# The output projection of token-block pairs by seven Strassen products in place of eight

**Trace summary.** One profiled execution on the slowest core, in us unless ns is written; L12 is line 12 of the kernel. 1 busy time (PEld: TensorE's weight loads), 2 busy tenths in 40 slices (PEclk: granted clock), 3 DMA queues, 4 the chain that ended last, 5 costly groups with the idle time before them and its releaser, 6 DMA issues.

```text
span 206.9 us, 2749 instructions; the slowest of 8 cores (205.0 to 206.9 us)
## 1 busy us (share of the span) xinstructions
PE 198.7 (96%) x1010; PEld 166.8 (81%) x1010; DVE 144.7 (70%) x250; ACT 116.2 (56%) x218; POOL 46.5 (22%) x44
## 2 busy tenths in 40 slices
PE   7899999999999999999999999999999999999970
PEld 6599888988888878888888888788888788888860
DVE  0678398999988998697599979849624835452423
ACT  4368374738999459935995774395305561411120
POOL 1003000005900900402039926666000000000000
PEclk9999999999999999999999999999999999999996
DMA  5999798296050860000852205891058202323203
GB/s 107 272 286 295 232 306 286 55 276 207 2 105 6 218 182 0 0 3 13 209 183 51 55 2 104 204 235 68 0 78 226 101 3 101 101 101 105 101 0 101
DMA packets 14428, 25.78 MB, mean 125 GB/s; under 512 B 1408, under 2 KB 4544, under 8 KB 14416
## 3 DMA queue, kind: packets, MB, share of 16 engines
q1 hardware_dynamic: 13840, 24.55, 42.9%
q0 software_dynamic: 288, 0.60, 1.7%
q10 hardware_dynamic: 288, 0.46, 0.7%
HBM read 22.99 MB, written 2.62 MB: 124 GB/s over the span
## 4 chain that ended last, share of the span: by engine, by line
PE 93%; DMA 3%; DVE 1%; SPq 0%; issue 0%; ACT 0%; DVEq 0%
PE wide L447 21%; PE proj_a L447 21%; PE proj_b L447 21%; PE wide L511 6%; PE wide L575 4%; PE pv L613 4%; PE pv L514 3%; DMA wq_raw<-in_w_in 3%; PE proj_a L511 2%; PE wide L514 2%; PE wide L491 2%; PE wide L441 2%; PE pv L447 1%; PE pv L441 1%; PE pv L495 1%; PE wide L495 1%
## 5 line engine op out<-in xcount | busy, mean ns | idle before, releaser
L447 PE MATMUL wide<-ring,yt 128*128 128x512 f32 (+1 forms) x216 | 44.7, 367 | 0.0
L447 PEld LDWEIGHTS wide<-ring,yt 128*128 128x128 f32 x216 | 37.2, 189 | 6.8 <-DVE ring L1035 0.3
L447 PE MATMUL proj_b<-ring,xt 128*128 128x512 f32 x144 | 35.6, 394 | 0.0
L1035 DVE TENSOR_TENSOR ring<-ring_raw,ring 128x1024 fp32r<-128x1024 f32 x24 | 29.8, 1260 | 8.1 <-ACT ring L698 7.9
L447 PE MATMUL proj_a<-ring,xt 128*128 128x512 f32 x144 | 35.2, 393 | 0.0
L447 PEld LDWEIGHTS proj_a<-ring,xt 128*128 128x128 f32 x144 | 26.6, 188 | 5.4
L447 PEld LDWEIGHTS proj_b<-ring,xt 128*128 128x128 f32 x144 | 26.5, 188 | 5.3
L698 ACT ACTIVATE ring<-ring_raw 128x1024 fp32r<-128x1024 f32 x24 | 24.4, 1051 | 7.9 <-DMA ring_raw<-in_w_out 7.8
L372 POOL TENSOR_SCALAR_AFFINE_SELECT probs_t<-probs_t 128x512 fp32r<-128x512 f32 x16 | 14.6, 931 | 38.5 <-ACT probs_t L698 35.1
L839 ACT ACTIVATE squares_out<-wide 128x512 f32<-128x512 f32 (+1 forms) x9 | 4.9, 548 | 27.1 <-PE wide L447 27.1
L511 PE MATMUL wide<-xt,wq 128*128 128x512 f32 x54 | 15.3, 392 | 0.0
(11 more groups left out here) (155 smaller groups left out, 338.9 us busy)
## 6 DMA issues: line engine op xcount, KB each, us to landing
ring_raw<-in_w_in SPq DMA_DIRECT2D x16, 512.0 KB, 7.2
ring_raw<-in_w_out SPq DMA_DIRECT2D x8, 512.0 KB, 6.4
wq_raw<-in_w_in SPq DMA_DIRECT2D x6, 384.0 KB, 11.7
xt_raw<-in_x_turned SPq DMA_DIRECT2D x7, 320.0 KB, 9.0
xs<-in_x_rows SPq DMA_DIRECT2D x4, 512.0 KB, 5.4
out<-xs SPq DMA_DIRECT2D x7, 256.0 KB, 2.7
wq_raw<-in_w_in SPq DMA_DIRECT2D x6, 128.0 KB, 6.3
ws_raw<-in_w_spatial SPq DMA_DIRECT2D x1, 512.0 KB, 15.2
```

The lines of the kernel that those rows point to most:

```text
L447: ins = pe.matmul(target, stationary(part), moving(w), start=(first and part == 0 and w == 0), stop=(last and part == 1))
L1035: dve.tensor_tensor(ring_part(ring, g, i, 1), ring_part(ring_raw, g, i, 1), ring_part(ring, g, i, 0).bitcast(F32), ALU.subtract).then_inc( ...
```

**Starting point.**

- device time, median of 3 runs: 208.43 us (208.15 to 208.77)
- span of the profiled execution, slowest core: 206.9 us
- spans of the 8 cores: 205.0 to 206.9 us
- TensorE busy, matmuls: 198.7 us (96%)
- VectorE busy: 144.7 us (70%)
- ScalarE busy: 116.2 us (56%)
- GpSimd busy: 46.5 us (22%)
- chain that ended last, TensorE's share: 93%

**Task.**

```python
def hybrid_layer(x, pre_g, w_in, ln_g, ln_b, w_s, b_s, sinks, rel_bias, w_out, post_g):
    h = rms_norm(x, pre_g)
    proj = h @ w_in                                   # 1024 -> 2816
    a_uv, a_z, q, k, v, b_z = jnp.split(proj, splits, axis=-1)
    a_uv = jax.nn.gelu(a_uv)
    u, vv = jnp.split(a_uv, 2, axis=-1)
    y_a = chunked_spatial_gating(u, vv, ln_g, ln_b, w_s, b_s) * jax.nn.silu(a_z)     # 512 wide
    y_b = sliding_window_sink_attention(q, k, v, sinks, rel_bias) * jax.nn.silu(b_z) # 512 wide
    y = jnp.concatenate([y_a, y_b], axis=-1) @ w_out  # (tokens x 1024) @ (1024 x 1024)
    return x + rms_norm(y, post_g)
```

**Patch.** For each pair of blocks (a, b) = (0, 1), (2, 3), the product of a 2x2 arrangement of quarters (block by attention or gated half of the 1024 inner columns) with the 2x2 quarters of w_out is formed by the seven products of Strassen's method in Winograd's form. Product j of pair p has a factor (128 tokens x 512 inner columns: a quarter, or a sum of quarters) and a weight (512 x 512), in 4 k tiles x 3 matmuls of 512 columns. The last product (2, 1) is cut in two halves of 256 columns. Weights 1, 2 and 3 are quarters as they are; 4, 5, 6 and 7 are differences, of which GpSimd forms 7, 6 and 4 and VectorE forms 5. All seven are split into high and low: seven in place of four quarters, two instructions of 128x1024 for each part. GpSimd also forms the low part of weight 3, two factors of the second pair, and four low parts of factors. The products accumulate in PSUM or are summed by VectorE (`sum_steps`, `sum_sums`, `sum_late`, `sum_y`) between products. Blocks are finished in the order 1, 0, 3, 2. The weights are loaded as four quarters of 1 MB.

```diff
+        first_banks = [wide[:, 0, :], wide[:, 3, :]]
+        step_banks = [wide[:, 1, :], proj_a[:, :]]
+        sum_banks = [wide[:, 2, :], proj_b[:, :]]
+        late_bank = wide[:, 0, :]
...
+        PRODUCTS = [(1, 0), (1, 1), (2, 0), (7, 0), (6, 0), (4, 0), (5, 0), (7, 1), (3, 0), (6, 1), (3, 1), (5, 1),
+                    (4, 1), (2, 1)]
+        W_QUARTERS = {(r, c): wo_rows[:, KH * (2 - r):KH * (3 - r), HALF * (c - 1):HALF * c]
+                      for r in (1, 2) for c in (1, 2)}
+        w11_raw, w12_raw, w22_raw, w21_raw = wo_raw[:, 6], wo_raw[:, 7], wo_raw[:, 4], wo_21_raw
+        w_sums = {7: wo_step_raw, 5: wo_raw[:, 5], 6: wo_raw[:, 7], 4: wo_raw[:, 2]}
+        w_unsplit = {1: w11_raw, 2: w21_raw, 3: w22_raw, **w_sums}
+        w_hi = {1: wo_11_hi, 2: wo_21_hi, 3: wo_late[:, 1], 4: wo_late[:, 0], 5: wo[:, 3], 6: wo[:, 1], 7: wo[:, 0]}
+        w_lo = {1: wo[:, 6], 2: wo_21_lo, 3: wo[:, 4], 4: wo[:, 2], 5: wo[:, 5], 6: wo[:, 7], 7: wo_step_lo}
+
+        HI_ORDER = ((1, 0), (1, 1), (2, 0), (7, 0), (4, 0), (6, 0), (5, 0), (3, 0), (7, 1), (2, 1), (4, 1), (6, 1),
+                    (3, 1), (5, 1))
+        LO_ORDER = ((1, 0), (1, 1), (2, 0), (7, 0), (4, 0), (6, 0), (5, 0), (3, 0), (2, 1), (4, 1))
+        LO_POOL = ((7, 1), (6, 1), (3, 1), (5, 1))
+        SUM_ORDER = ((7, 0), (5, 0), (6, 0), (3, 0), (5, 1), (3, 1))
+        SUM_POOL = ((7, 1), (6, 1))
+
+        W_SUM_ORDER = (7, 6, 4)
+        W_HI_ORDER = (1, 2, 7, 6, 5, 4, 3)
+        W_LO_ORDER = (1, 2, 7, 6, 5, 4)
...
+        def factor(j, p, part):
+
+            place = nth(j, p) % FACTORS
+            return (factor_0, factor_1)[place][:, part] if place < 2 else factors[:, place - 2, part]
...
+        def wait_place(engine, j, p):
+            if nth(j, p) >= FACTORS:
+                engine.wait_ge(multiplied, nth(j, p) - FACTORS + 1)
...
+        PIECES = [(0, 0, HALF, (2, 0)), (1, 0, HALF, (4, 0)), (1, HALF, D, (5, 0)), (0, HALF, D, (3, 0)),
+                  (2, HALF, D, (5, 1)), (3, HALF, D, (5, 1)), (3, 0, HALF, (4, 1)), (2, 0, HALF // 2, (2, 1)),
+                  (2, HALF // 2, HALF, (2, 1))]
+        FINISHED = (1, 0, 3, 2)
+        PART_ORDER = (0, 1, 3, 2)
+        OUT_CHUNKS = [(t, a, e) for t in FINISHED for u, a, e, _ in PIECES if u == t]
         BESIDE = len(OUT_CHUNKS) - 2
+        SUMMED = range(1, len(PIECES) - 1)
+        LAST_PIECE = {t: max(o for o, piece in enumerate(PIECES) if piece[0] == t) for t in FINISHED}
...
+            sp.wait_ge(scored, 2 * OWN)
+            sp.dma_start(post_gain[:, :], post_g[0].partition_broadcast(P)).then_inc(post_gain_in, 16)
+            for i, (quarter, target) in enumerate((((1, 1), w11_raw), ((1, 2), w12_raw), ((2, 2), w22_raw))):
+                sp.wait_ge(w_used, PAIRS * ZB + i + 1)
+                sp.dma_start(target, W_QUARTERS[quarter]).then_inc(wo_in[quarter], 16)
+            sp.wait_ge(attended, OWN)
+            sp.dma_start(w21_raw[:, :, :], W_QUARTERS[2, 1]).then_inc(wo_in[2, 1], 16)
+            wait_w_hi(sp, 2, 1)
+            wait_w_lo(sp, 2, 1)
+            wait_w_summed(sp, 4, 1)
+            for t in range(2):
+                sp.dma_start(xs[:, t, :], x_rows[t + 1]).then_inc(xs_in[t], 16)
...
+            def sum_w(j, left, right):
+                if j == 7:
+                    pool.wait_ge(wo_in[2, 2], WO_IN)
+                    pool.wait_ge(wo_in[1, 2], WO_IN)
+                    pool.wait_ge(b_gated, OWN)
+                elif j == 6:
+                    wait_w_summed(pool, 5, 1)
+                    wait_w_summed(pool, 7, 1)
+                else:
+                    pool.wait_ge(wo_in[2, 1], WO_IN)
+                    wait_w_summed(pool, 6, 1)
+                    pool.wait_ge(w_used, PAIRS * ZA + 3)
+                for c in range(2):
+                    tiles = slice(2 * c, 2 * c + 2)
+                    pool.tensor_tensor(w_sums[j][:, tiles, :], left[:, tiles, :], right[:, tiles, :],
+                                       ALU.subtract).then_inc(wo_summed, 1)
...
+            sum_w(7, w22_raw, w12_raw)
+            sum_w(6, w22_raw, w_sums[5])
+            sum_w(4, w21_raw, w_sums[6])
+            split_w3()
+            sum_factor_7()
+            factor_lo(7, 1)
+            sum_factor_6()
+            factor_lo(6, 1)
+            factor_lo(3, 1)
+            factor_lo(5, 1)
...
-            def project_y(o, between):
-                t, a, e = OUT_CHUNKS[o]
-                g, start = WO + a // HALF, a % HALF
-                if o >= 4:
-
-                    pe.wait_ge(y_gained_set, o - 3)
-                if a == 0:
-                    pe.wait_ge(yt_lo_set, 2 * t + 2)
-                for j, k in enumerate(tiles_of(g)):
-                    if t == 0 and j % 2 == 0:
-                        pe.wait_ge(w_lo_set, split_count(g, j // 2))
-                    last = products(wide[:, o % 4, 0:e - a], lambda part: yt[:, t % 2, part, k, :],
-                                    lambda w: ring[:, slot_of(g), k, w, start:start + e - a], j == 0, j == KT - 1)
-                    for step in between.get((o, j), ()):
-                        step()
-                last.then_inc(y_projected, 1)
+            def multiply(j, p, target, columns, first):
+
+
+                for k in range(KH):
+                    if p == 0 and k % 2 == 0:
+                        wait_w_lo(pe, j, k // 2)
+                    for part, w in ((0, 0), (0, 1), (1, 0)):
+                        ins = pe.matmul(target, factor(j, p, part)[:, k, :], (w_hi, w_lo)[w][j][:, k, columns],
+                                        start=first and k == part == w == 0, stop=k == KH - 1 and part == 1,
+                                        skip_group_check=not first)
+                ins.then_inc(multiplied, 1)
+
+            def project_y():
+                whole = slice(0, HALF)
+                for j, p in PRODUCTS:
+                    wait_factor(pe, j, p)
+                    if j == 1:
+                        multiply(j, p, first_banks[p], whole, True)
+                    elif j == 2:
+                        pe.wait_ge(first_copied, p + 1)
+                        if p == 0:
+                            multiply(j, p, first_banks[p], whole, False)
+                        else:
+                            early, last = slice(0, HALF // 2), slice(HALF // 2, HALF)
+                            pe.wait_ge(late_summed, 1)
+                            multiply(j, p, late_bank[:, early], early, True)
+                            multiply(j, p, first_banks[p][:, last], last, False)
+                    elif j == 7:
+                        if p == 1:
+                            pe.wait_ge(proj_read, OWN * ZA)
+                        multiply(j, p, step_banks[p], whole, True)
+                    elif j == 4:
+                        pe.wait_ge(steps_summed, p + 1)
+                        multiply(j, p, step_banks[p], whole, False)
+                    elif j == 6:
+                        multiply(j, p, sum_banks[p], whole, True)
+                    elif j == 5:
+                        pe.wait_ge(sums_summed, p + 1)
+                        multiply(j, p, sum_banks[p], whole, False)
+                    elif p == 0:
+                        pe.wait_ge(y_summed, 2)
+                        multiply(j, p, sum_banks[p], whole, False)
+                    else:
+                        pe.wait_ge(y_gained_set, 1)
+                        multiply(j, p, late_bank, whole, True)
+                    if (j, p) == (4, 0):
+                        turn_y(2)
+                    if (j, p) == (5, 0):
+                        turn_y(3)
...
-                project_y(o, turns)
+            project_y()
...
             split(ZA, 2)
             split(ZA, 3)
+            split_w(1)
             gate_silu()
             copy_attention(3)
-            split(WO, 0)
             leave(ZA, 0)
-            split(WO, 1)
-            split(WO, 2)
-            turned_hi(0, 1)
+            factor_hi(1, 0)
+            split_w(2)
+            factor_hi(1, 1)
             leave(ZA, 1)
-            split(WO, 3)
-            turned_hi(0, 0)
-            turned_hi(1, 1)
+            factor_hi(2, 0)
             leave(ZA, 2)
-            split(WO + 1, 0)
-            turned_hi(1, 0)
-            split(WO + 1, 1)
+            factor_hi(7, 0)
+            split_w(7)
+            factor_hi(4, 0)
+            factor_hi(6, 0)
+            factor_hi(5, 0)
             leave(ZA, 3)
-            split(WO + 1, 2)
-            split(WO + 1, 3)
-            for o, (t, a, e) in enumerate(OUT_CHUNKS):
+            split_w(6)
+            copy_first(0)
+            split_w(5)
+            split_w(4)
+            copy_first(1)
+            factor_hi(3, 0)
+            split_w(3)
+            square_y(0)
+            factor_hi(7, 1)
+            square_y(1)
+            factor_hi(2, 1)
+            square_y(2)
+            factor_hi(4, 1)
+            factor_hi(6, 1)
+            factor_hi(3, 1)
+            factor_hi(5, 1)
```

(191 more changed lines are left out.)

195 lines of the change are left out of this document (148 added, 47 removed).

**Estimate beforehand.** TensorE was taken to set the pace, with added VectorE work it waits for: -5.4 + 2 + 3.8 + 3 = +3.4 us at most, taken as +2.4, giving 210.8 us, range 207.3 to 214.8.

**Effect.** Slower: a run takes 6.7% more time than it did.

| | before | with the change |
|---|---|---|
| device time, median | 208.29 us (208.12 to 208.77, 4 runs) | 222.31 us (221.61 to 222.68, 4 runs) |
| ratio to before, same chip | | 1.067, 95% interval 1.065 to 1.069 |
| span of the profiled core | 206.9 us | 219.9 us |
| TensorE busy | 198.7 us (96%) | 199.4 us (91%) |
| VectorE busy | 144.7 us (70%) | 175.2 us (80%) |

What follows compares the result with a forecast made beforehand.

Steps and rivals of the forecast that it cites:

- That the output products would start as before, at 155.3 us: Start of the output stage on TensorE: 155.31 us with no wait before it; no term for a later start.
- The lengths of VectorE's steps: VectorE's added work: weight splits of 1.2 us each, sums of 0.7 us.
- The saving on TensorE: Output products: 24 of 192 full-width matmuls taken out, 24 x 0.227 = 5.4 us.
- The wait before the sixth product: Product (4, 0): TensorE waits 2 us for VectorE's weight splits and small steps and GpSimd's third difference.
- The wait before the product (6, 1) of the second pair: TensorE waits 3.8 us: a chain through finish(1) of about 9.6 us, while two products and a turn fill 5.8.
- The tail: After the last matmul: 6.5 us before, about 3 us more with finish(3) and block 2's steps on VectorE.
- The sum: Whole kernel: -5.4 + 2 + 3.8 + 3 = +3.4 us at most, taken as +2.4 for quicker GpSimd and overlapping waits.

Runs made afterwards that it cites:

- the first finish alone: Changed kernel with the finish of block 1 moved behind the second pair's factor sums (5, 1), (3, 1) and low part (4, 1): 225.92 us, 1.067 of the kernel before.

**Why the prediction was wrong.**

The prediction was slower, 210.8 us with a range up to 214.8; measured were 222.3. The direction was right, the size wasn't.

- **That the output products would start as before, at 155.3 us, was the step that failed.** The sum had no term for it: I took it, without a reason, that the new work ahead of the products costs nothing. They started at 162.6 us, after a wait of TensorE of 5.3 us and 12 matmuls at the low clock. The cause: GpSimd's weight differences hold up VectorE. Six subtractions on VectorE whose inputs both lie in SBUF took 16.9 us while GpSimd formed differences of 128x1024, and 8.1 us with nearly all of two differences left out; the gating of token block 1, behind them in the queue, ended 9 us sooner, TensorE's wait before it turned that block vanished with the half clock behind it, and two cores at full clock ended at 210.7 and 212.3 us instead of 217.3 to 221.0. This is the main cause.
- **The lengths of VectorE's steps** I took from stretches in which GpSimd was idle (1.2 us for 128x1024, 0.7 for 128x512). VectorE's timeline of the kernel before has the other length as well, under GpSimd's gates (136.4 to 142.9 us):

```profile
139.94 1.79 DVE L1203 TENSOR_TENSOR u_act<-u_act,z_act 128x512 f32<-128x512 f32 x1
...
145.62 0.68 DVE L1203 TENSOR_TENSOR u_act<-u_act,z_act 128x512 f32<-128x512 f32 x1
```

  The same gating took 1.79 us beside a busy GpSimd and 0.68 beside an idle one. The Trainium skill (SBUF — State Buffer, Who interferes with whom) says that a VectorE instruction with two SBUF inputs contends with a GpSimd instruction that reads SBUF, and that one with at most one SBUF input, outside VectorE's two-port modes, does not. The traces agree: with one input in PSUM a step of 128x512 kept 0.68 us beside a busy GpSimd.
- **The hold-up isn't enough by itself.** With six GpSimd subtractions on numbers that nobody reads added to the kernel before, VectorE's steps stretched in the same way and the time stayed (0.9994, 0.998 to 1.001). It costs because the change also fills VectorE's queue: 166.1 us busy with two differences left out and little hold-up, against 144.7 before. (The 175.2 us of the changed kernel have some 11 us of hold-up in them.) Moving one step forward therefore gave nothing: with the gate of block 1 first, TensorE waited 9.1 us at the third product instead. And moving the differences to VectorE, which frees it of GpSimd there, gave 1.077 of the kernel before, since its 7 us of extra steps pushed other splits under GpSimd's later work.
- **The saving on TensorE**, 24 matmuls or 5.4 us, was right: 24 x 0.23 us.
- **The wait before the sixth product** was put at 2 us and measured 0.7. It was too large by itself, and not made smaller by the late start: with two differences left out the products started at 153.9 us, and this wait was 0.7 us as well.
- **The wait before the product (6, 1) of the second pair, the tenth,** was put at 3.8 us from the chain of steps through the finish of block 1, and measured 4.0. The chain was the right one: with both finishes behind the sums of the second pair the wait was 0.2 us, and the ratio fell from 1.042 to 1.021 on one chip. That the size agrees so well is in part luck. The terms add up to 9.5 us, not 9.6, and the chain took 10.3; what fills it was put at 5.8 us and took 6.3. Not counted was what follows an idle TensorE: the granted clock was near 0.5 for the next 12 matmuls, 2.6 us more on the slowest core and 1.5 or more on every other.
- **The tail** was put 3 us longer and measured 2.7 (9.2 against 6.5 us), for the reason given: the finish of block 3 still ran on VectorE when the last product ended.
- **The sum** of those terms, 3.4 us, I cut to 2.4 on the guess that GpSimd would be quicker and waits overlap. GpSimd's sums of 512 columns did take 1.3 instead of 1.6 us, but the waits before the turn, the sixth product and the tenth came one after another and added up.

Of the 11.5 us between forecast and time, the late start is 7.3, the low clock behind the second wait 2.6, short gaps between products 1.2, the cut in the sum 1.0, and time outside the profiled span 0.9; the two waits and the tail, put too large, give 1.4 back.

**What to carry to other kernels.**

Before work goes to GpSimd, look at what VectorE runs beside it: a subtraction of two SBUF operands there takes two to four times its length while GpSimd's does, and only room in VectorE's queue pays for that. Where TensorE's clock falls after a wait, the wait costs more than its length: over the eight cores of the changed kernel 1.0 to 2.3 us behind waits of 5.0 to 5.8, and 1.5 to 2.6 us behind one of 4.0. When a product's inputs come from a full queue, a change of order can move the wait to a later product that depends on it, as it did with the gate and with the first finish alone. Take work, or what holds it up, out of the queue; or move back what no product waits for, past every step that one does wait for, as with both finishes.

**What the runs showed of the hardware.**

- A VectorE pair of 128x512 took 5.70 us under GpSimd's differences of 3.0 us each: each short step lasted about as long as one GpSimd instruction, and four times its own 0.68 us. The Trainium skill (SBUF — State Buffer, SBUF: two separate sides) calls the ports that VectorE and GpSimd share an exclusive lock, held for the whole instruction. These lengths fit that; no run here tells it from other ways of taking turns.
- After a wait of 5.33 us the granted clock was 0.50 from 156 to 162 us, after one of 4.03 us 12 matmuls took 5.49 us; after waits of 0.6 to 0.8 us there was no fall. One and the same wait can have the fall behind it or not: before the third product all eight cores of the changed kernel waited 2.5 to 2.7 us on the chip of 228.9 us, and on four of them the next 12 matmuls took 4.4 to 5.5 us, on the other four 3.0.
- The same kernel before took 208.3, 212.0, 228.9 and 228.8 us on four chips; in the changed kernels profiled on the second the granted clock was 0.81 from 140 to 155 us, and in those on the last two from about 14 to 173 us. The loss by the change was 1.067 on the first and 1.042 on the third: the first wait was 1.5 to 1.7 us there, not 5.0 to 5.8. Cores of the third chip that kept a full clock lost as much as on the first: 219.4 and 219.9 us against 204.8 to 206.1.
